# Second pass: three gathered tiles at each attention step, and one for every two units of weights in all panels

**Profiler page.** One profiled execution on the slowest core, in us unless ns is written; L12 is line 12 of the kernel. 1 busy time (PEld: TensorE's weight loads), 2 busy tenths in 40 slices (PEclk: granted clock), 3 DMA queues, 4 the chain that ended last, 5 costly groups with the idle time before them and its releaser, 6 DMA issues.

```text
span 2983.1 us, 20843 instructions
## 1 busy us (share of the span) xinstructions
PE 2318.4 (78%) x7823; PEld 1382.1 (46%) x7823; DVE 1824.3 (61%) x1913; ACT 798.0 (27%) x1003; POOL 706.6 (24%) x522
## 2 busy tenths in 40 slices
PE   6989999979879787699889887976887002777775
PEld 5877777867765335243333334565432001222222
DVE  5868888866667747443333335488366997444545
ACT  4767777755552103010000001222110001000100
POOL 0000000000000115111111111277114287454553
PEclk9999999989989999999999998956999556999998
DMA  6968999977377999999999999898989899999998
GB/s 251 359 268 330 369 372 359 377 261 270 115 279 299 411 379 364 421 422 422 421 422 421 421 416 376 317 349 326 391 340 412 332 396 422 422 422 422 422 422 338
DMA packets 160881, 1084.05 MB, mean 363 GB/s; under 512 B 17404, under 2 KB 25628, under 8 KB 32269
## 3 DMA queue, kind: packets, MB, share of 16 engines
q1 hardware_dynamic: 86844, 545.55, 47.1%
q0 software_dynamic: 73936, 537.17, 44.4%
HBM read 1080.51 MB, written 2.15 MB: 363 GB/s over the span
## 4 chain that ended last, share of the span: by engine, by line
DMA 41%; PE 32%; DVE 13%; POOL 4%; ACT 4%; issue 4%; SPq 0%; DVEq 0%; ACTq 0%
DMA ring<-in_weights_dram 17%; PE ps L577 14%; DMA row<-in_peer_v_dram,expert 12%; PE ps L563 7%; DMA kv_mem<-in_weights_dram 6%; DMA row<-in_peer_u_dram,expert 4%; DVE w_lo L1424 4%; POOL row L2050 3%; PE ps L1007 3%; PE ps L568 3%; DVE resid L1570 3%; ACT w_hi L1021 2%; DMA work<-in_weights_dram 2%; DVE row L1544 2%; PE ps L542 1%
## 5 line engine op out<-in xcount | busy, mean ns | idle before, releaser
L1544 DVE CUSTOM_DVE_ANT_0 row<-row,xn 128x2048 f32<-128x2048 f32 x215 | 490.4, 2290 | 511.8 <-PE ps L577 338.0
L2050 POOL DMA_INDIRECT row<-in_peer_u_dram,expert x215 | 263.0, 1223 | 1540.3 <-PE ps L577 906.2
L577 PE MATMUL ps<-ring,act 128*128 128x512 f32 (+2 forms) x1072 | 480.0, 599 | 54.5 <-DMA ring<-in_weights_dram 52.5
L1424 DVE TENSOR_TENSOR w_lo<-ring,w_hi 128x2048 fp32r<-128x2048 f32 (+2 forms) x196 | 436.0, 2228 | 115.7 <-ACT w_hi L1021 79.1
L2050 POOL DMA_INDIRECT row<-in_peer_v_dram,expert x201 | 305.2, 1519 | 538.1 <-DVE resid L1570 342.5
L1570 DVE SCALAR_TENSOR_TENSOR resid<-row,route,resid 128x2048 f32<-128x2048 f32 x132 | 310.1, 2349 | 197.6 <-PE ps L577 128.1
L1021 ACT ACTIVATE w_hi<-ring 128x2048 fp32r<-128x2048 f32 (+2 forms) x196 | 366.1, 1868 | 186.8 <-DMA ring<-in_weights_dram 136.0
L577 PEld LDWEIGHTS ps<-ring,act 128*128 128x128 f32 x1072 | 202.2, 194 | 310.3 <-issue 223.0
L1007 PE MATMUL ps<-row,act 128*128 128x512 f32 x552 | 259.6, 614 | 96.5 <-DMA row<-in_peer_v_dram,expert 95.2
L1007 PE MATMUL ps<-ring,act 128*128 128x512 f32 x296 | 140.7, 620 | 246.8 <-ACT act L1104 203.3
L563 PE MATMUL ps<-w_hi,act_hi 128*128 128x512 f32 (+1 forms) x752 | 216.2, 410 | 15.9 <-ACT w_hi L1021 10.7
(11 more groups left out here) (211 smaller groups left out, 2506.4 us busy)
## 6 DMA issues: line engine op xcount, KB each, us to landing
ring<-in_weights_dram SPq DMA_DIRECT2D x334, 1024.0 KB, 7.3
resid<-in_weights_dram SPq DMA_DIRECT2D x56, 1024.0 KB, 7.0
kv_mem<-in_weights_dram SPq DMA_DIRECT2D x56, 1024.0 KB, 23.7
work<-in_weights_dram SPq DMA_DIRECT2D x22, 1024.0 KB, 23.6
hid<-in_weights_dram SPq DMA_DIRECT2D x12, 1024.0 KB, 10.1
ring<-in_weights_dram SPq DMA_DIRECT2D x14, 816.0 KB, 8.9
kv_mem<-bias_rows SPq DMA_DIRECT2D x4, 1024.0 KB, 13.7
row<-in_peer_u_dram,expert POOLq DMA_INDIRECT x215, 12.2
```

What stands on the lines that cost most here:

```text
L577: mm = e.matmul(ps[bank][:, :m], x[:, k, :], landed(n)[:, at + c:at + c + m], start=begin, stop=ends and k == ks[-1][0], **nochk)
L1424: e.tensor_tensor(unit(w_lo, n), landed(n), unit(w_hi, n).bitcast(F32), ALU.subtract).then_inc(*lo_split.tick(n))
L1544: e.tensor_tensor_reduce(out=row[:, :], in0=row[:, :], in1=xn[:, :], scale=1.0, scalar=0.0, op0=ALU.mult, op1=ALU.add, accum_out=hidden[:, ...
L2050: e.indirect_dma_start(rows[s][:, :], None, tables[which], bass.IndirectOffsetOnAxis(ap=expert[:, t, j:j + 1], axis=0)).then_inc(row_in[s] ...
```

**Timings so far.**

- time, median of 3 runs: 2996.53 us (2991.83 to 3001.85)
- the profiled execution's own time, and its span: 2984.85 us, 2983.1 us
- busy: TensorE, VectorE, ScalarE, GpSimd: 78%, 61%, 27%, 24%
- moved by DMA over the span: 1084.05 MB, mean 363 GB/s
- one tile's dot product on VectorE (L1544): 2290 ns
- one tile's weighted add on VectorE (L1570): 2349 ns
- the chain that ended last: DMA, TensorE, VectorE: 41%, 32%, 13%
- eight matmul records of a 1 MB unit in the second pass (L577), end to end: 3.44 us

**Computes.**

```python
def first_block(x, ...):
    hn = rms_norm(h, norm_mix_g[0])
    h = h + stick_breaking_attention(hn, sb_w_qkv[0], q_g, k_g, sb_w_o[0])       # 16 heads
    h = h + squared_relu_mlp(rms_norm(h, norm_mlp_g[0]), mlp_w_in, mlp_w_out)    # hidden 8192

def second_block(x, ...):
    h = h + hybrid_mixer(rmsnorm(h, attn_norm), w_in, ..., w_out)                # 16 + 16 heads
    h = h + peer(rmsnorm(h, ffn_norm), wq, subkeys, u, v)
    return rmsnorm(h, final_norm)

def peer(xn, wq, subkeys, u, v):          # 8 heads, 16 experts each: 128 slots for a token
    ...
    idx = e1 * PEER_NKEYS + e2            # which rows of the tables u and v (16384 x 2048)
    gate = jax.nn.softmax(sc, axis=-1)
    h = jax.nn.gelu(jnp.einsum('cd,chkd->chk', xc, u[ic]))
    return jnp.einsum('chk,chkd->cd', gc * h, v[ic])
```

**Modification.** Which tiles are gathered, in which order and into which buffers stays the same. Only the number of them that VectorE takes at each place of the second pass changes: a wo unit goes from 1 to 1 for every two units (8 a panel to 4), an MLP panel from 5 to 4, a step of either attention from 2 to 3. Counted over the pass: wo 16 to 8, MLP 80 to 64, stick-breaking attention 20 to 30, mixer attention 48 to 72, all other panels 55 as before; 219 to 229 in all, of 240 that VectorE takes for this tile. `DOTTED_AT`, where ScalarE turns a finished half of the dot products into weights, follows from the counts.

```diff
         for name, *_ in panels_of:
             for u in range(UNITS):
-                if name[0] in ("in", "out"):
-                    slot_steps[name, u] = int(u % 2 or u == 4)
-                elif name[0] == "wo":
-                    slot_steps[name, u] = 1
-                else:
-                    slot_steps[name, u] = (u % 2) if name != ("qkv", 0) or u > 2 else 0
+                slot_steps[name, u] = (u % 2) if name != ("qkv", 0) or u > 2 else 0
             if name == ("qkv", 5):
-                slot_steps.update({("stick", g): 2 for g in range(NG[1] + 2)})
+                slot_steps.update({("stick", g): 3 for g in range(NG[1] + 2)})
             if name == ("q2", 1):
-                slot_steps.update({("mixer", n): 2 for n in range(len(UNIT_LIST[1]))})
+                slot_steps.update({("mixer", n): 3 for n in range(len(UNIT_LIST[1]))})
```

**Forecast.** It took DMA as full in the MLP panels (421 GB/s), with TensorE binding too at four tiles, and stick-breaking attention as full. Terms -32 - 18 + 25 + 35 - 10 - 3 gave about -3 us, leaned to 2990 us; range 2968 to 3015 us.

**Outcome.** The kernel needs nearly the same time, 0.47% more.

The changed kernel takes 3006.01 us (median of 14 runs) against 2993.03 us for the kernel before, measured beside it; the ratio is 1.0047 with a 95% interval of 1.0032 to 1.0062. It is slower by about 14 us. The same bytes move and the engines do the same work. GpSimd's busy time has grown from 706.6 to 748.2 us, since more gathers are issued in the mixer's attention, where one takes about 2.4 us to issue (113.7 us there before, 164.3 after); beside that only the span has grown.

What follows compares the result with a forecast made beforehand.

Steps and rivals of the forecast that it cites:

- a better overlap of TensorE's part in the panels: MLP panels: TensorE's part may overlap better than reckoned, so the forecast leans a little below the sum, to 2990 us.
- a side to which it had given 26%: Whole kernel: slower by over 0.3%, chance 0.26, beside faster by over 0.3% at 0.41 and within 0.3% at 0.33.
- the price of the mixer's 24 added tiles: Mixer's attention: 15% of DMA idle, VectorE busy 77%; steps go from about 6.8 to 8.2 or 8.3 us, costing about 35 us.
- The stop that makes the kernel slower: Last wq panel: slot 102 needs slot 97's buffer, freed only after the panel; GpSimd, VectorE and routing stop, costing 15 us.
- A tile moves but is not removed, so the change pays only where it fills idle DMA.: Whole second pass: transfers are moved about and none removed, so only filling idle DMA gains; a 1 MB tile takes 2.49 us.
- MLP panels at 30.4 us each, 32 us back: MLP panels: four tiles instead of five take each panel from 32.4 to 30.4 us; 16 panels give back about 32 us.
- wo 18 us back: The two wo panels: each loses four tiles, together giving back some 18 us.
- The strongest way to slower: MLP panels run like the four-tile qkv panels, 33.7 us each, and give nothing back: about 3025 us; no separate chance given.
- Stick-breaking attention, ten more tiles at their full price, 25 us: Stick-breaking attention: already full, VectorE at 38.5 of 40 us and DMA at 1.00, so ten more tiles cost 25 us.
- Behind the pass 25 us fewer, 15 us of it lost again to the stop: Tail behind the pass: ten tiles fewer save 25 us of DMA, 15 us goes to the stop, 10 us is left.
- The last panel 3 us shorter without gathers: Last panel of the pass: without gathers it may win 3 us.

**Why the prediction was wrong.**

The prediction was 2990 us, 6.5 us below the 2996.5 us then known for the kernel before: a sum of -3 us, and 3.5 us more for a better overlap of TensorE's part in the panels. Measured was 14 us above the kernel before (ratio 1.0047), a side to which it had given 26%. **The step that failed is the price of the mixer's 24 added tiles: 35 us in the sum, 54.5 us in the trace.** The stop that makes the kernel slower was foreseen, and at its right size.

**The main cause of the measured slowdown is a stop of the gathers, from inside the last panel to behind it.** The change lets VectorE take 229 tiles inside the pass instead of 219, and so it asks for slot 102 (a gathered tile) inside the last panel of weights. That tile's gather waits for the buffer of slot 97, which TensorE reads only after the panel. GpSimd waited 43.0 us, and in the three 10 us from 2220 on DMA moved 294, 82 and 0 GB/s. With TensorE's slots moved to begin four behind the last tile of the pass, and the changed counts kept, the tail fell from 89.4 to 73.6 us and the ratio from 1.0047 to 0.9984. The kernel before with its slots chosen in the same way, four behind its own last tile of the pass, gave 0.9984 as well. So the new counts without the stop are worth nothing that these runs could resolve (each ratio is known to about 0.15%), and the stop is what is left: the 0.63% between the changed kernel and its repair, less the 0.16% of the choice, about 0.47% or 14 us. The stop put into the kernel before with no tile moved lengthened the tail by 15.1 us (ratio 1.0041, 1.0016 to 1.0065).

Point by point:

- *A tile moves but is not removed, so the change pays only where it fills idle DMA.* Right, and it carries the case. With the stop away, taking the mixer's 24 extra tiles back out gave 54.8 us there, 3.0 in the mix and wq panels, and cost 56.5 us in the tail; the time was 2988.04 us against 2986.96, which is level.
- *MLP panels at 30.4 us each, 32 us back; wo 18 us back.* Right: 29.8 us a panel, 35.9 and 16.6 us back. The strongest way to slower, that they would run like the qkv panels, which have four tiles each and took 33.7 us, did not come: TensorE was busy 96 us of 100 in them, and DMA stayed at 421 GB/s.
- *Stick-breaking attention, ten more tiles at their full price, 25 us.* Right: 21.2 us.
- *The mixer's attention, 35 us more, since its steps go from 6.8 to 8.2 or 8.3 us.* This is the step that failed. It measured 54.5 us; the steps went from 6.6 to 8.9 us. A step of 8.2 to 8.3 us is what DMA needs if it is full (our reading: 0.85 of 6.8 us, and 2.49 us for the third tile), so all of the stage's idle DMA was to be filled. But VectorE set the pace. The prediction took it as busy 77%, from two windows that reach into the panels on either side; within the stage it was busy 138.5 of 157 us, 88%. The 24 tiles brought 56 us of work (194.5 of 212 us busy after) and its idle time hardly fell, from 18.5 to 17.5 us. The longest pieces of it are three single waits for TensorE's logits, of 6.2, 6.8 and 6.5 us before (the first begins ahead of the stage) and 6.2, 4.3 and 4.1 us after. At nearly all other steps VectorE came from one instruction to the next without a wait, so a tile put there cost its whole 2.35 us. That VectorE and not DMA is the limit is read from the trace; no run made VectorE's part shorter.
- *Behind the pass 25 us fewer, 15 us of it lost again to the stop.* Right in mechanism and size: the tail fell by 6.9 us where 10 were expected, and taking the stop away gave 15.8. *The last panel 3 us shorter without gathers*: not seen, the mix and wq panels together kept their length (131.7 and 131.5 us).

So the loss that the prediction saw was there in full, and the gain that was to outweigh it, idle DMA filled in the mixer, was mis-sized: the stage held 24 us of idle DMA before (0.15 of 158 us) and still 19 us after (0.09 of 213 us). With 54.5 in the place of 35, the sum of -3 us becomes +16.5, against 14 measured.

One thing stays open. With the stop away, the tail still has a gap of 11.6 us, up to VectorE's choice of experts for the next token tile. The kernel before, with ten tiles more left for the tail, does not show it. It was not tried apart, so what the new counts would be worth without it is not known.

**What to carry to other kernels.**

Read an engine's busy share from windows cut at the stage's own ends; windows of round numbers showed 77% here where the stage had 88%. Even then the idle time can lie in a few single waits, and an engine that is 88% busy may have no room for more work, so price added work at its full duration unless the trace shows a wait at the very place it goes to. Where buffers pass in turn through a queue that issues strictly in order, ask for each item who frees its buffer and where that reader stands in its own program; an item wanted a few places earlier can end up in front of its buffer's reader, and then the whole queue stands. Here that cost 14 us. When a control moves a second thing along with the first, find out what it was before judging. Here the kernel before, with TensorE's slots at the same numbers as in the repaired kernel, took 3008.99 us, because they began 14 slots behind its last tile of the pass and not 4; with 4 it took 2988.42 us.

**What the runs showed of the hardware.**

An indirect gather's issue on GpSimd took 0.94 us for nearly all tiles of the panels and for half of those of the tail, and mostly 2.15 to 2.85 us while VectorE did its weighted adds back to back, in the mixer of the changed kernel (the third line is an issue beside which VectorE stood idle):

```profile
1943.10 2.16 POOL L2045 DMA_INDIRECT row<-in_peer_v_dram,expert  x1 [0.30 <-issue]
1945.57 2.85 POOL L2045 DMA_INDIRECT row<-in_peer_v_dram,expert  x1 [0.30 <-issue]
...
2006.57 0.94 POOL L2045 DMA_INDIRECT row<-in_peer_v_dram,expert  x1 [0.30 <-issue]
```

The mean over the mixer's units is 2354 ns (2453 ns in the kernel before), and with the 0.3 us between two it comes to about 2.65 us a tile, close to the 2.49 us that the transfer needs. The Trainium skill, "GPSIMD Engine Reference", section "Specifications", says that GpSimd's SBUF interfaces are shared with VectorE and contend with instructions that have two SBUF inputs; the weighted add has two, and the trace agrees. It did not decide this case: the mixer's steps took 8.9 us for three tiles, VectorE being busy 194.5 of 212 us.

The granted clock of TensorE in the mixer's units was 0.63 before and 0.59 after, a mean of stretches at its two levels (1.00 is 2.4 GHz, 0.50 is 1.2 GHz). TensorE was busy 110 of 157 us before and 117 of 212 after. In the standstill of the gathers, behind panels that kept TensorE busy without a break, it stayed at 1.00.
